# Feed-forward gate and up products as seven half-size block products in place of eight, in a two-layer transformer kernel

### What is the reference?

```python
def swiglu(x, wg, wu, wd):
    return (jax.nn.silu(x @ wg) * (x @ wu)) @ wd

def second_block(x, ...):
    for l in range(DEPTH):        # DEPTH = 2
        x = layer_norm(ALPHA * x + 0.5 * swiglu(x, ffn_wg[l, 0], ffn_wu[l, 0], ffn_wd[l, 0]), ln_g[l, 0], ln_b[l, 0])
        m = token_mix(x, ...)
        x = layer_norm(ALPHA * x + m, ln_g[l, 1], ln_b[l, 1])
        x = layer_norm(ALPHA * x + 0.5 * swiglu(x, ffn_wg[l, 1], ffn_wu[l, 1], ffn_wd[l, 1]), ln_g[l, 2], ln_b[l, 2])
    return x
```

### Which lines change?

Four of the 22 hidden tiles of a stage stay as they were. The other 18 are taken in nine pairs. For a pair, the gate product (256 hidden columns by 1024 features by 512 tokens) is one unit called a quad, and so is the up product. A quad is cut into 2 x 2 blocks on both sides, and its four output blocks are made from seven block products instead of eight (the Winograd form of Strassen's scheme): each product is 4 x 3 = 12 matmuls of 128 x 128 weights by 256 columns, so a quad has 84. VectorE forms four sums of weight blocks per quad (`add_quarters`), ScalarE and GpSimd or VectorE split the sums and the blocks into high and low parts, and VectorE and ScalarE combine the seven products into the output. Sums of the activations are made once per stage. The down product is made in three chunks of 6, 8 and 8 hidden tiles, each added to `X` as it ends; the chunks stand between the quads. The stage's loops are unrolled. Weight arrays are laid out to match. The core of the diff:

```diff
@@ -1882,8 +1882,15 @@
-        KH = KF // 2
-        DN = KH * P
+        CONV, PAIRS = 4, (KF - 4) // 2
+        CHUNKS = ((0, 6), (6, 8), (14, 8))
+        HALF, QUARTER = T // 2, KD // 2 * P
+        FFN_UNITS = ([("tile", n) for n in range(CONV)] + [("quad", n) for n in range(2)]
+                     + [("down", n) for n in range(4)] + [("quad", n) for n in range(2, 10)]
+                     + [("down", n) for n in range(4, 8)] + [("quad", n) for n in range(10, 18)]
+                     + [("down", n) for n in range(8, 12)])
+        NU = len(FFN_UNITS)
+        PRODUCTS = dict(tile=2, quad=7, down=2)
 
...
+                    for u in range(2, NU):
+                        sp.wait_ge(self.low, self.split_count(u - 2))
+                        if quad(u - 2) is not None:
+                            sp.wait_ge(*quads_added(quad(u - 2), 3))
+                        sp.dma_start(RAW[:, slot(u % 2), 0:self.size(u)], self.source(u)).then_inc(self.loaded[u % 2], 16)
+                        if u == 3 and half == 0:
+                            sp.wait_ge(*before.finished)
+                            sp.dma_start(par[:, 0:P2N], dr["par2"][self.l]).then_inc(self.s_par, 16)
                     if after:
                         for n in range(2):
-                            sp.wait_ge(self.low, KF + 2 * KD - 1 + n)
+                            sp.wait_ge(self.low, self.split_count(NU - 2 + n))
...
                 def _(pool):
+                    def hidden_low(n, tile):
+                        pool.wait_ge(self.hid_high, n)
+                        pool.tensor_tensor(hid(1, tile), pt[:, tile % 2, :], hid(0, tile).bitcast(F32),
+                                           ALU.subtract).then_inc(self.hid_low, 1)
+
+                    def first_sum_low(u, q):
+                        pool.wait_ge(*rounded(q, 1))
+                        b = slot(u % 2)
+                        pool.tensor_tensor(WP[:, b, 1, 3 * QUARTER:], sums[:, 0, :], WP[:, b, 0, 3 * QUARTER:].bitcast(F32),
+                                           ALU.subtract).then_inc(self.low, 1)
+
+                    def quarters_low(u, q):
+                        pool.wait_ge(*rounded(q, 2))
+                        b = slot(u % 2)
+                        for n in range(3):
+                            at = slice(n * QUARTER, (n + 1) * QUARTER)
+                            last = pool.tensor_tensor(WP[:, b, 1, at], RAW[:, b, QUARTER + at.start:QUARTER + at.stop],
+                                                      WP[:, b, 0, at].bitcast(F32), ALU.subtract)
+                        last.then_inc(self.low, 1)
...
+                    for u in units:
+                        nxt = u + 1
+                        if u and u - 1 < CONV:
+                            hidden_low(u, u - 1)
+                        d = up_pair(u - 1)
+                        if d is not None:
+                            hidden_low(CONV + 2 * d + 1, tiles(d)[1])
+                        if quad(nxt) is not None:
+                            first_sum_low(nxt, quad(nxt))
+                        if d is not None:
+                            hidden_low(CONV + 2 * d + 2, tiles(d)[0])
+                        if quad(nxt) is not None:
+                            quarters_low(nxt, quad(nxt))
+                        elif 1 < nxt < NU:
+                            self.lower(pool, nxt)
                     if after:
...
+                    def run_quad(u, q):
+                        b = slot(u % 2)
+                        kept_quarters = lambda i: lambda a, k: WP[:, b, a, i * QUARTER + k * P:i * QUARTER + (k + 1) * P]
+                        sum_quarters = lambda i: lambda a, k: more[:, b, a, i * QUARTER + k * P:i * QUARTER + (k + 1) * P]
+                        a22, a11, a12, s1 = (kept_quarters(i) for i in range(4))
+                        s3, s2, s4 = (sum_quarters(i) for i in range(3))
+                        part = lambda k0, t0: lambda a, k: XS[:, a, k0 + k, t0:t0 + HALF]
+                        b11, b21, b22 = part(0, 0), part(4, 0), part(4, HALF)
+                        n1, t2, n3, n4 = (lambda a, k, n=n: xt[:, a, n, k, :] for n in range(4))
+
+                        def multiply(w, x, n, first):
+                            for k in range(4):
+                                for i, (wa, xa) in enumerate(passes):
+                                    last = pe.matmul(bank(q, n), w(wa, k), x(xa, k), start=(first and k == 0 and i == 0),
+                                                     stop=(k == 3 and i == 2), skip_group_check=True)
+                            last.then_inc(self.product, 1)
+
+                        pe.wait_ge(self.low, self.split_count(u))
+                        if q < 2:
+                            pe.wait_ge(self.ready, CONV - 1 + q)
+                        else:
+                            d = (q - 2) // 2
+                            pe.wait_ge(*((self.ready, CONV + 3 * d + 1) if q % 2 else (self.activated, CONV + 3 * d + 1)))
+                        multiply(a11, b11, 0, True)
+                        pe.wait_ge(*sums_split(q))
+                        if q >= 2:
+                            pe.wait_ge(self.combined, 5 * (q - 2) + 4)
+                        if q in (3, 11):
+                            pe.wait_ge(self.added, 8 * (q // 8) + 7)
+                        multiply(s2, t2, 1, True)
+                        if q == 0:
+                            pe.wait_ge(self.ready, CONV)
+                        if q >= 2:
+                            pe.wait_ge(self.combined, 5 * (q - 2) + 5)
+                        if q in (3, 11):
+                            pe.wait_ge(self.added, 8 * (q // 8) + 8)
+                        multiply(s1, n1, 2, True)
+                        pe.wait_ge(self.combined, 5 * q + 1)
+                        multiply(s3, n3, 1, False)
+                        pe.wait_ge(self.copied, q + 1)
+                        multiply(a12, b21, 0, False)
+                        pe.wait_ge(self.combined, 5 * q + 2)
+                        multiply(a22, n4, 1, False)
+                        pe.wait_ge(self.combined, 5 * q + 3)
+                        multiply(s4, b22, 2, False)
+
+                    def run_down(u, n):
+                        b, c = slot(u % 2), n // 4
+                        first, kt = CHUNKS[c]
+                        done = first + kt
+                        q = (1, 9, 17)[c]
+                        pe.wait_ge(self.low, self.split_count(u))
+                        for e in range(2):
+                            m = 2 * (n % 4) + e
+                            if m < 2:
+                                pe.wait_ge(self.combined, 5 * q + 4 + m)
+                            else:
+                                pe.wait_ge(self.added, 8 * c + m - 1)
+                            for i in range(kt):
+                                k = i if i < kt - 2 else 2 * kt - 3 - i
+                                if m == 0 and i in (0, kt - 2, kt - 1):
+                                    pe.wait_ge(self.hid_low, done - 2 + max(0, i - kt + 3))
+                                if c == 2 and m == KD - 1 and i == 5:
+                                    ln.first_sums(pe)
+                                for j, (w, x) in enumerate(passes):
+                                    at = (e * kt + k) * P
+                                    last = pe.matmul(PS[:, 4 + m % 2, :], WP[:, b, w, at:at + P], hid(x, first + k),
+                                                     start=(i == j == 0), stop=(i == kt - 1 and j == 2))
+                            last.then_inc(self.product, 1)
+                            if c == 2 and m == 2:
+                                ln.spread_shift(pe)
 
                     pe.wait_ge(self.low, 1)
...
+                    for u in range(CONV, NU):
+                        kind, n = FFN_UNITS[u]
+                        if kind == "quad":
+                            run_quad(u, n)
+                        else:
+                            run_down(u, n)
...
+                    def hidden_high(count, tile):
+                        act.wait_ge(self.ready, count)
+                        if chunk_of(tile):
+                            act.wait_ge(*down_product(chunk_of(tile) - 1, KD - 1))
+                        act.copy(hid(0, tile), pt[:, tile % 2, :]).then_inc(self.hid_high, 1)
...
+                    def first_sum_high(u, q):
+                        act.wait_ge(*self.finished_with(u - 2))
+                        act.wait_ge(*quads_added(q, 1))
+                        act.copy(WP[:, slot(u % 2), 0, 3 * QUARTER:], sums[:, 0, :]).then_inc(self.wide, 1)
+
+                    def quarters_high(u):
+                        b = slot(u % 2)
+                        act.wait_ge(self.loaded[u % 2], 16 * (u // 2 + 1))
+                        act.copy(WP[:, b, 0, 0:3 * QUARTER], RAW[:, b, QUARTER:]).then_inc(self.wide, 1)
+
+                    def sums_high(u, q):
```

(187 more changed lines are left out.)

189 lines of the change are left out of this document (103 added, 86 removed).

### Where does the old version spend its time?

One profiled execution on the slowest core, in us unless ns is written; L12 is line 12 of the kernel. 1 busy time (PEld: TensorE's weight loads), 2 busy tenths in 40 slices (PEclk: granted clock), 3 DMA queues, 4 the chain that ended last, 5 costly groups with the idle time before them and its releaser, 6 DMA issues. The chain is left out here.

```text
span 3174.6 us, 39298 instructions
## 1 busy us (share of the span) xinstructions
PE 3070.6 (97%) x15352; PEld 2478.9 (78%) x15352; DVE 1241.9 (39%) x1997; ACT 928.7 (29%) x1623; POOL 1391.7 (44%) x1074
## 2 busy tenths in 40 slices
PE   8999999989999999999999999999999999999998
PEld 5887777778777788887767888878888776788886
DVE  8466244746433222222375322332222237532233
ACT  4356442435453211103463211021110346421101
POOL 2443445524343545445341544454444434154542
PEclk8999999999999999999999999999999999999999
DMA  6222315213231222232110222222222221022222
GB/s 262 100 82 105 101 57 210 103 67 113 87 110 40 73 101 92 85 97 95 67 41 28 93 97 93 91 90 101 98 85 92 86 80 41 28 92 93 88 91 72
DMA packets 45861, 287.78 MB, mean 91 GB/s; under 512 B 5496, under 2 KB 6008, under 8 KB 18680
## 3 DMA queue, kind: packets, MB, share of 16 engines
q1 hardware_dynamic: 42480, 270.32, 24.2%
q10 hardware_dynamic: 3240, 15.53, 1.5%
HBM read 283.67 MB, written 2.16 MB: 90 GB/s over the span
## 5 line engine op out<-in xcount | busy, mean ns | idle before, releaser
L1926 POOL TENSOR_TENSOR w_parts<-w_raw,w_parts 128x512 fp32r<-128x512 f32 (+1 forms) x544 | 703.2, 1321 | 752.9 <-DVE w_parts L2061 702.4
L1986 PE MATMUL PS<-x_parts,w_parts 128*128 128x512 f32 x4224 | 961.1, 390 | 4.5 <-ACT x_parts L799 4.5
L1986 PEld LDWEIGHTS PS<-x_parts,w_parts 128*128 128x128 f32 x4224 | 793.4, 188 | 173.7 <-issue 5.3
L139 POOL TENSOR_TENSOR w_parts<-w_raw,w_parts 128x512 fp32r<-128x512 f32 x380 | 532.6, 1432 | 820.4 <-ACT w_parts L128 790.6
L369 PE MATMUL PS<-x_parts,w_parts 128*128 128x512 f32 x2784 | 698.6, 397 | 14.8 <-POOL w_parts L139 13.7
L369 PEld LDWEIGHTS PS<-x_parts,w_parts 128*128 128x128 f32 x2784 | 521.2, 189 | 135.5 <-POOL w_parts L139 17.8
L2027 PE MATMUL PS<-hidden_parts,w_parts 128*128 128x512 f32 x2112 | 482.9, 390 | 0.0
L2027 PEld LDWEIGHTS PS<-hidden_parts,w_parts 128*128 128x128 f32 x2112 | 396.2, 188 | 83.8 <-issue 1.9
L2068 DVE TENSOR_TENSOR ffn_buffers<-PS,ffn_buffers 128x512 f32<-128x512 f32 x88 | 60.9, 692 | 732.1 <-PE PS L1986 708.9
L128 ACT CAST w_parts<-w_raw 128x2048 fp32r<-128x2048 f32 (+1 forms) x92 | 172.1, 1870 | 140.6 <-PE PS L369 52.3
L2061 DVE CAST w_parts<-w_raw 128x2048 fp32r<-128x2048 f32 (+1 forms) x144 | 156.9, 1089 | 113.4 <-PE PS L2027 113.4
(11 more groups left out here) (396 smaller groups left out, 3116.2 us busy)
## 6 DMA issues: line engine op xcount, KB each, us to landing
w_raw<-in_w_gu SPq DMA_DIRECT2D x88, 1024.0 KB, 4.7
w_raw<-in_w_in SPq DMA_DIRECT2D x70, 1024.0 KB, 4.8
w_raw<-in_w_d SPq DMA_DIRECT2D x64, 704.0 KB, 4.0
w_raw<-in_w_out SPq DMA_DIRECT2D x24, 1024.0 KB, 4.8
m_all<-in_w_next SPq DMA_DIRECT2D x14, 1024.0 KB, 8.2
m_all<-in_w_gate SPq DMA_DIRECT2D x8, 1024.0 KB, 4.8
ssd_buffers<-decay_rows ACTq DMA_DIRECT2D x16, 512.0 KB, 3.9
m_all<-in_w_next ACTq DMA_DIRECT2D x2, 1024.0 KB, 14.1
```

What stands on the lines that cost most here:

```text
L139: last = pool.tensor_tensor(parts[:, self.slot(u), 1, at:to], raw[:, self.slot(u), at:to], parts[:, self.slot(u), 0, at:to].bitcast(F32), ...
L1926: last = pool.tensor_tensor(WP[:, b, 1, at:to], RAW[:, b, at:to], WP[:, b, 0, at:to].bitcast(F32), ALU.subtract)
L1986: return pe.matmul(PS[:, 2 * b + g, :], WP[:, slot(b), w, c:c + P], XS[:, x, k, :], start=start, stop=stop)
```

### How long did it take before?

| | |
|---|---|
| Time, median of 3 runs | 3177.03 us (3175.68 to 3179.43) |
| Span of the profiled execution, first to last instruction | 3174.6 us |
| TensorE matmul (PE) busy | 3070.6 us, 97% |
| TensorE weight load (PEld) busy, overlaps PE | 2478.9 us, 78% |
| VectorE (DVE) busy | 1241.9 us, 39% |
| ScalarE (ACT) busy | 928.7 us, 29% |
| GpSimd (POOL) busy | 1391.7 us, 44% |
| Mean granted TensorE clock, 1 is full speed | 0.989 |

### Did it help?

Slower: a run takes 2.8% more time than it did.

The changed kernel took 3267.31 us (median; 3262.86 to 3271.74) against 3178.23 us before in the same comparison: a ratio of 1.0281, 95% interval 1.0262 to 1.0300. It is slower by 89 us.

The account below looks back on a forecast made before the run. The prediction took a program-order chain of ScalarE and VectorE to bound the changed loop. Pairs +43 us, chunk boundaries about -20 and down chunks about +15 summed to +38 us: 3215 us, between 3125 and 3275.

Parts of the forecast that it names:

- the pairs of hidden tiles: Feed-forward loop: +43 us over the 36 pairs of four stages, less about 20 us at chunk boundaries.
- the third term: Way into a feed-forward stage, the four whole tiles before the first quad: the forecast gave no size for it.
- The pace of the small matmuls: TensorE, quads: 256-column matmuls cost about 120 ns, so a pair costs at least 20.2 us, 1.6 us less.
- A chain of ScalarE and VectorE outlasts TensorE: Quad loop: program-order work of 9.7 us a quad plus 3.5 a pair, about 23.0 us a pair against 21.8 before.
- the durations taken from the profile before: Chain operations, interpolated from casts and adds shown: split of sums 1.82 us, adds two quads ahead 2.64 us.
- laying the operations end to end: Quad loop: ScalarE and VectorE operations added up in program order, 9.7 us a quad.
- the edges of the chunks: The first pair after each of 12 chunk boundaries starts without backlog: about -20 us.
- The down product in three chunks: Down product: each chunk waits for its last hidden tiles, about +15 us.

### Why was the prediction right in direction and wrong in size?

The forecast was 3215 us, 38 us slower; measured were 3267 us, 89 us slower. In its own terms it had +23 us for the pairs of hidden tiles, +15 for the down product and nothing for the way into a feed-forward stage; the starts of the matmuls give +37, +5 and +46 over the four stages. That 3267 us still lies inside its range of 3125 to 3275 is luck, since nothing in the range stood for the third term. What it rested on, step by step:

**The pace of the small matmuls: right.** It said that 256-column matmuls cost 120 ns and not half of the 227.5 ns of 512 columns, so that seven products in place of eight win only 1.6 us per pair of tiles. Undisturbed quads (the seven products for one weight matrix and two hidden tiles) took 10.08 us for 84 matmuls, 120 ns each; 18 of them are 181.4 us, where the 18 tiles before took 195.8. The change wins 14.4 us a stage, 58 us in all, on TensorE's own account.

**A chain of ScalarE and VectorE outlasts TensorE: right, and near in size, by errors that cancel in part.** The forecast added up, end to end, what the two engines do in program order around each quad. It put this chain at 23.0 us a pair of tiles against 21.8 before; in the middle of a chunk (the stretch of quads between two parts of the down product) a pair took 23.98. With VectorE's adds of weight blocks made thin (8 columns in place of 512), the pair fell to 21.01 us and the kernel from 3267 to 3199 us, though all matmuls stayed: the chain, not the products, set the pace there.

Three sizes were off. First, the durations taken from the profile before were too short: VectorE's operations with both operands in on-chip memory lengthened where they started inside a GpSimd operation (the split of three sums 2.48 in place of 1.82 us, the adds 3.31 in place of 2.64). In the kernel before, the 512-column subtraction that the interpolation starts from had begun 0.16 us ahead of GpSimd's each time, and it was GpSimd's that took longer, 1.67 us where its next ones took 1.29. With GpSimd's remainders made thin the split took 1.78 us, the pair 21.48 and the kernel 3202 us. Second, laying the operations end to end was too long: with the durations of the trace after, the same sum is 25.6 us by estimate, where the pair took 23.98. In the trace each ScalarE operation of the chain starts about 0.1 us before the one ahead of it ends, which is part of that. Third, the edges of the chunks gave back more than the 20 us of the forecast: nine pairs at 23.98 us would be 215.8 us a stage, and 205.0 were measured, so they gave back 43 us in four stages. Not only the first pair of a chunk was shorter; the last pair of each of the two long chunks took 22.31 us.

In sum the 18 quads of a stage lost 9.2 us against the tiles that they replace, 37 us in four stages, where the forecast had 43 - 20 = 23; about 2.4 us a stage of the 9.2 belong to the first quad, which began at half clock at the stage entry.

**The down product in three chunks: over-estimated.** Expected were +15 us for waits on the last hidden tiles before each chunk; the down product grew by 1.2 us a stage, 5 in all.

**The step that failed: the sum had no term for the way into the stage.** It counted pairs and chunk boundaries and left the four hidden tiles ahead of them, which stay whole, as they were. These took 55.9 us in place of 44.3, 46 us over four stages, which is half of the loss. Most of it is one wait of 8.7 us per stage in front of the first quad. ScalarE rounds that quad's weights, and its program puts this behind the Silu and the hidden rounding of the last whole tile; so it began when that tile had ended, and GpSimd's 6.5 us of splitting came after that with TensorE idle. With those casts (and VectorE's split of the sums) moved ahead of the tile's own work, and nothing else changed, the wait was gone and the kernel took 3231 us, 36 us less. The rest is the sums of activation blocks, which VectorE makes once per stage during the second tile: leaving them out, but for 8 columns of each block, gave back 15 us, most of it in the second and third tile (2.6 us a stage), and left the 8.7 us in place.

**The main cause of the slowdown**, then: TensorE's 14.4 us per stage are real, but lost time in the quads took back 23.6 us a stage, nearly all of it waits for the chain of ScalarE and VectorE (2.4 us are the first quad at half clock), and the weights of the first quad, prepared too late by program order, and the activation sums took another 11.6 us. Sum per stage: -14.4 + 23.6 + 11.6 + 1.2 = 22.0 us, times four 88 us. Whether a kernel without both kinds of wait would be faster than before was not tried.

The lengthening by GpSimd is what the Trainium skill, "SBUF — State Buffer", section "Who interferes with whom", states: a VectorE instruction with two inputs in on-chip memory contends with a GpSimd instruction that reads it. The Trainium skill adds on the same page, section "Summary: rules for kernel authors", that whichever comes second waits until the first has finished. This case's traces agree: of its 72 executions, the first 512-column add of a quad, with both inputs there, took 1.66 us in the 28 that started inside a GpSimd operation and 0.69 us in the other 44. VectorE's 256-column subtractions with one input in PSUM, the memory that TensorE writes, kept 0.42 us beside a busy GpSimd.

### What carries over to other kernels?

When a change trades matmul work for work on the other engines, follow each engine's program in order through one full period and through the first period of the stage: an operation that only prepares the next unit must not stand behind one that waits for the present unit's result. Price vector operations with two on-chip operands by their time beside a busy GpSimd if GpSimd will be busy and may start first, and price smaller matmuls by the start-to-start time of a dense stretch, not by their columns.

### What did the runs show of the hardware that was not expected?

A VectorE operation's own size can count for little beside its wait for GpSimd. In the run in which the activation sums were cut to 32 elements per partition, they ran while GpSimd was at work, and each of the four took 1.2 to 1.3 us, about as long as one GpSimd operation on 512 elements (1.28 us). Two splits of the same size took 0.28 us together in the same run while GpSimd was idle. One of the four groups of VectorE in that run:

```profile
L2289 DVE TENSOR_TENSOR x_combined<-x_all 128x32 f32<-128x32 f32 x4 | 5.1, 1279 | 0.0
```

In the middle of a chunk the changed kernel shows the two 512-element adds of one quad, the first beside a busy GpSimd, the second after it had ended. Timeline of GpSimd:

```profile
2309.63 6.29 POOL L2058 TENSOR_TENSOR w_parts<-w_raw,w_parts 128x512 fp32r<-128x512 f32 x3
```

And of VectorE:

```profile
2314.80 1.66 DVE L2312 TENSOR_TENSOR ffn_buffers<-ffn_buffers,w_raw 128x512 f32<-128x512 f32 x1
2316.50 0.69 DVE L2314 TENSOR_TENSOR ffn_buffers<-ffn_buffers,w_raw 128x512 f32<-128x512 f32 x1
```

And the wait of 8.68 us in front of the first quad cost more than itself: the granted clock was 1.00 in the tile before it and 0.50 (1.2 of 2.4 GHz) in the 2.72 us after it, in which 12 matmuls ran that otherwise take 1.44 us. In the next 2.52 us it was 0.59. With the wait taken away, by the casts of the first quad ahead of the last tile, the granted clock was 1.00 in the first two products and they ran at full pace.
